# Folding the RMSNorms of a one-layer decoder step into the products before them

**Trace summary.** The page is one execution under the profiler, slowest core; times in us unless marked ns, Lnnn a source line. Parts: engine busy times, 40 slices in busy tenths (PEclk is TensorE's granted clock), DMA queues, the critical chain, the costliest instruction groups (busy, mean ns, idle before and its releaser), DMA issues.

```text
span 2881.0 us, 40660 instructions
## 1 busy us (share of the span) xinstructions
PE 2540.8 (88%) x16047; PEld 2390.4 (83%) x16047; DVE 1222.1 (42%) x2814; ACT 621.4 (22%) x1097; POOL 901.7 (31%) x557
## 2 busy tenths in 40 slices
PE   5999999999976889999797439788799999999996
PEld 3999999999975689999554326788699999999995
DVE  1322222222233889999754652343512322222224
ACT  4211111111013432322454204100411111111113
POOL 1623222222214113988000520422542222222220
PEclk6999999999987999999997657899899999999998
DMA  3111111111021124543241110610121111111101
GB/s 103 59 45 45 58 44 44 45 45 45 16 96 41 52 74 132 184 159 110 104 156 53 30 16 3 227 52 15 52 67 44 45 45 45 45 45 45 45 16 59
DMA packets 183645, 187.44 MB, mean 65 GB/s; under 512 B 18612, under 2 KB 164264, under 8 KB 180888
## 3 DMA queue, kind: packets, MB, share of 16 engines
q1 hardware_dynamic: 163432, 131.06, 15.3%
q0 software_dynamic: 2944, 35.65, 3.4%
q10 hardware_dynamic: 17120, 18.52, 1.9%
HBM read 157.99 MB, written 25.78 MB: 64 GB/s over the span
## 4 chain that ended last, share of the span: by engine, by line
PE 43%; DVE 11%; issue 8%; POOL 4%; ACT 3%; DMA 0%; SPq 0%; DVEq 0%; ACTq 0%; POOLq 0%
PE ps L232 17%; PE ps L248 9%; PE ps L1896 3%; PE ps L1882 3%; PE ps L606 3%; DVE x_T L788 3%; PE ps L897 1%; PE ps L1631 1%; PE ps L885 1%; DVE selection_moves L776 1%; POOL normed_split L110 1%; DVE x_T L1648 1%; PE ps L84 1%; ACT probs L975 1%; PE ps L910 1%
## 5 line engine op out<-in xcount | busy, mean ns | idle before, releaser
L232 PE MATMUL ps<-normed_split,f_weights_split 128*128 128x344 f32 x6336 | 1014.8, 322 | 25.2 <-issue 13.1
L232 PEld LDWEIGHTS ps<-normed_split,f_weights_split 128*128 128x128 f32 x6336 | 1009.8, 190 | 28.1 <-issue 14.5
L248 PE MATMUL ps<-f_hidden_split,f_down_split 128*128 128x344 f32 x3168 | 504.4, 320 | 11.9 <-issue 11.9
L248 PEld LDWEIGHTS ps<-f_hidden_split,f_down_split 128*128 128x128 f32 x3168 | 501.4, 189 | 12.5 <-issue 12.5
L279 DVE TENSOR_TENSOR f_hidden<-f_silu,ps 128x344 f32<-128x344 f32 x132 | 67.7, 513 | 875.4 <-PE ps L232 866.9
L606 PE MATMUL ps<-normed_split,in_weights_split 128*128 128x344 f32 (+1 forms) x2520 | 414.6, 326 | 22.1 <-POOL normed_split L110 13.6
L606 PEld LDWEIGHTS ps<-normed_split,in_weights_split 128*128 128x128 f32 (+1 forms) x2520 | 404.8, 190 | 28.9 <-POOL normed_split L110 14.3
L289 DVE SCALAR_TENSOR_TENSOR x_T<-ps,x_T 128x344 f32<-128x344 f32 x528 | 272.9, 517 | 231.8 <-PE ps L248 231.7
L196 POOL TENSOR_TENSOR f_hidden_split<-f_hidden,f_hidden_split 128x344 fp32r<-128x344 f32 x132 | 122.8, 930 | 593.2 <-DVE f_hidden_split L282 593.2
L202 POOL TENSOR_TENSOR f_down_split<-f_down_raw,f_down_split 128x1024 fp32r<-128x1024 f32 x44 | 104.3, 2390 | 436.2 <-ACT f_down_split L166 436.2
L188 POOL TENSOR_TENSOR f_weights_split<-f_weights_raw,f_weights_split 128x1024 fp32r<-128x1024 f32 x88 | 210.3, 2411 | 81.0 <-ACT f_weights_split L150 81.0
(11 more groups left out here) (317 smaller groups left out, 2268.4 us busy)
## 6 DMA issues: line engine op xcount, KB each, us to landing
f_weights_raw<-in_w_gate SPq DMA_DIRECT2D x44, 512.0 KB, 3.9
f_weights_raw<-in_w_up SPq DMA_DIRECT2D x44, 512.0 KB, 4.3
f_down_raw<-in_w_down SPq DMA_DIRECT2D x44, 512.0 KB, 3.5
in_weights_raw<-in_w_in SPq DMA_DIRECT2D x34, 512.0 KB, 3.9
gates_T<-projected ACTq DMA_DIRECT2D x16, 516.0 KB, 4.0
gates<-gates_T SPq DMA_DIRECT2D x16, 516.0 KB, 4.6
x_meanwhile<-x_T SPq DMA_DIRECT2D x1, 4128.0 KB, 14.7
x_T<-x_meanwhile SPq DMA_DIRECT2D x1, 4128.0 KB, 17.9
```

The source lines that it names most:

```text
L232: mm = nc.tensor.matmul(m.ps[:, NCH * half + c, :CH], m.wh[:, 2 * e + half, a, k * P:(k + 1) * P], m.xn[:, k, b, cols(c)], start=(k == 0 a ...
L248: mm = nc.tensor.matmul(m.ps[:, 6 + n % 2, :CH], m.dh[:, e, a, o * P:(o + 1) * P], m.hh[:, 2 * par + e, b, cols(c)], start=(e == 0 and t = ...
```

**Starting point.**

- median of 3 runs: 2874.92 us (2863.15 to 2882.35)
- the profiled execution's own time: 2882.76 us
- its span: 2881.0 us
- mean granted TensorE clock: 0.929
- TensorE matmul busy: 2540.8 us, 88%
- TensorE weight load busy: 2390.4 us, 83%
- VectorE busy: 1222.1 us, 42%
- ScalarE busy: 621.4 us, 22%
- GpSimd busy: 901.7 us, 31%

**Reference program.**

```python
def rmsnorm(x, g):
    xf = x.astype(jnp.float32)
    y = xf * lax.rsqrt(jnp.mean(xf * xf, axis=-1, keepdims=True) + NORM_EPS)
    return (y * g.astype(jnp.float32)).astype(x.dtype)

def swiglu(x, w_gate, w_up, w_down):
    return (jax.nn.silu(x @ w_gate) * (x @ w_up)) @ w_down
...
        x = x + 0.5 * swiglu(rmsnorm(x, g_ffn1[l]), w1_gate[l], w1_up[l], w1_down[l])
        h = rmsnorm(x, g_mix[l])
        b, t = x.shape[:2]
        q, k, v, qi, ki, wi, u, gates = jnp.split(h @ w_in[l], PROJ_SPLITS, axis=-1)
...
        merged = g_a * (o_a @ w_pa[l]) + g_b * (o_b @ w_pb[l])
        x = x + merged @ w_out[l]
        x = x + 0.5 * swiglu(rmsnorm(x, g_ffn2[l]), w2_gate[l], w2_up[l], w2_down[l])
...
    y_prompt = rmsnorm(xp, g_final)
    y_sample = rmsnorm(xs, g_final)
```

**Modification.** Each of the three later norms is taken into the last product of the stage before it. That product runs chunk by chunk (all 8 output tiles of 344 tokens, then the next 344), and the sums of squares, the scaling and the split of a chunk are issued between the products of the next. The first norm is computed on x as its rows land (token by token, with ScalarE's accumulated squares), and both normed and raw rows are transposed, most of them between the first gate and up products, which are ordered by chunk over two hidden tiles (`EARLY`). The first weights of a stage are loaded and split ahead of it, the split down and output weights get a second buffer, and TensorE's loop over the pairs is unrolled. The final rows are staged by ScalarE and VectorE, half each, in three buffers. The barriers around the norms go; three are left around attention and state space. Buffers get fixed addresses, so that those of one stage don't overlap what the one before still reads. At the projection, GpSimd issues its eight gathers of past index keys ahead of its part of the norm. The core of the diff:

```diff
+def norm_square(nc, act, m, s, n):
+
+    c, k = divmod(n, KD)
+    if n >= 3:
+        act.wait_ge(s.sum, s.was.sum + n - 2)
+    nc.scalar.activation(m.sg[:, n % 3, :], m.x[:, k, cols(c)], ACT.Square).then_inc(s.sq, 1)
+
+
+def norm_root(nc, act, m, s, c):
+    act.wait_ge(s.var, s.was.var + c + 1)
+    nc.scalar.activation(m.rstd[:, 1, :], m.rstd[:, 0, :], ACT.Sqrt).then_inc(s.std, 1)
+
+
+def norm_high(nc, act, m, s, n):
+    c, k = divmod(n, KD)
+    act.wait_ge(s.xn, s.was.xn + n + 1)
+    nc.scalar.activation(m.xn[:, k, 0, cols(c)], m.hf[:, n % 3, :], ACT.Copy).then_inc(s.hi, 1)
+
+
+def norm_sum(nc, pe, m, s, n):
+
+    c, k = divmod(n, KD)
+    pe.wait_ge(s.sq, s.was.sq + n + 1)
+    nc.tensor.matmul(m.ps[:, NCH + c, :CH], m.ones[:], m.sg[:, n % 3, :],
+                     start=(k == 0), stop=(k == KD - 1)).then_inc(s.sum, 1)
+
+
+def norm_variance(nc, dve, m, s, c):
+    dve.wait_ge(s.sum, s.was.sum + KD * (c + 1))
+    nc.vector.tensor_scalar(m.rstd[:, 0, :], m.ps[:, NCH + c, :CH], 1.0 / D, EPS, ALU.mult,
+                            ALU.add).then_inc(s.var, 1)
+
+
+def norm_inverse(nc, dve, m, s, c, scaled, was):
+
+    dve.wait_ge(s.std, s.was.std + c + 1)
+    if c:
+        dve.wait_ge(scaled, was + KD * c)
+    nc.vector.reciprocal(m.rstd[:, 2, :], m.rstd[:, 1, :]).then_inc(s.rs, 1)
+
+
+def norm_scaled(nc, dve, m, s, gain, n):
+    c, k = divmod(n, KD)
+    if k == 0:
+        dve.wait_ge(s.rs, s.was.rs + c + 1)
+    if n >= 3:
+        dve.wait_ge(s.lo, s.was.lo + n - 2)
+    nc.vector.scalar_tensor_tensor(out=m.hf[:, n % 3, :], in0=m.x[:, k, cols(c)],
+                                   scalar=gain[:, k:k + 1], in1=m.rstd[:, 2, :],
+                                   op0=ALU.mult, op1=ALU.mult).then_inc(s.xn, 1)
+
+
+def norm_low(nc, pool, m, s, n):
+    c, k = divmod(n, KD)
+    pool.wait_ge(s.hi, s.was.hi + n + 1)
+    nc.gpsimd.tensor_tensor(m.xn[:, k, 1, cols(c)], m.hf[:, n % 3, :],
+                            m.xn[:, k, 0, cols(c)].bitcast(F32), ALU.subtract).then_inc(s.lo, 1)
+
+
+N_X = NCH * KD
+SUM_LAG = 3
...
+def close_pe(last_product, summed):
+
+    for n in range(N_X + SUM_LAG):
+        if n < N_X:
+            last_product(n)
+        if n >= SUM_LAG:
+            summed(n - SUM_LAG)
+
+
+def close_dve(accumulate, variance, inverse, scaled):
+
+    for n in range(N_X):
+        accumulate(n)
         c, k = divmod(n, KD)
+        if c and k == 3:
+            variance(c - 1)
+        if n >= KD + 6:
+            scaled(n - KD - 6)
+        if c and k == 5:
+            inverse(c - 1)
+    scaled(N_X - KD - 6)
+    variance(NCH - 1)
+    for n in range(N_X - KD - 5, N_X - KD):
+        scaled(n)
+    inverse(NCH - 1)
+    for n in range(N_X - KD, N_X):
+        scaled(n)
+
+
+def close_act(x_is_final, square, root, high, aside=lambda n: None):
+
+    for n in range(N_X):
+        x_is_final(n)
+        square(n)
+        aside(n)
         c, k = divmod(n, KD)
+        if c and k == 4:
+            root(c - 1)
+        if n >= KD + 7:
+            high(n - KD - 7)
+    high(N_X - KD - 7)
+    root(NCH - 1)
+    for n in range(N_X - KD - 6, N_X):
+        high(n)
...
+def ffn_act_down(nc, act, m, s, p, par):
+    for e in range(2):
+        act.wait_ge(s.draw[e], s.was.draw + 16 * (p + 1))
+        if not (isinstance(p, int) and p < 2):
+            act.wait_ge(s.down, s.was.down + N_X * (p - 1))
+        nc.scalar.activation(m.dh[:, 2 * par + e, 0, :], m.dr[:, e, :], ACT.Copy).then_inc(s.dhi, 1)
+
...
+def ffn_pe(nc, pe, m, s, normed, sums_read, beside, banks_free, summed):
+
...
+            for half in range(2):
+                products(NCH * f + c, f, c, half)
+
+    def down_group(p, n, o, c):
+        if p or n >= 2:
+            pe.wait_ge(s.acc, s.was.acc + N_X * p + n - 1)
+        for e in range(2):
+            slot = 2 * (p % 2) + e
+            for t, (a, b) in enumerate(PASSES):
+                mm = nc.tensor.matmul(m.ps[:, 6 + n % 2, :CH], m.dh[:, slot, a, o * P:(o + 1) * P],
+                                      m.hh[:, slot, b, cols(c)],
+                                      start=(e == 0 and t == 0), stop=(e == 1 and t == 2))
+        mm.then_inc(s.down, 1)
+
+    def down(p):
         pe.wait_ge(s.hlo, s.was.hlo + NCH * (2 * p + 2))
         pe.wait_ge(s.dlo, s.was.dlo + 2 * p + 2)
+        if p == NPAIR - 1:
+            close_pe(lambda n: down_group(p, n, n % KD, n // KD), summed)
+        else:
+            for n in range(N_X):
+                down_group(p, n, n // NCH, n % NCH)
+
+    for j, (f, c) in enumerate(EARLY):
+        for half in range(2):
+            if c == 0:
+                pe.wait_ge(s.wlo, s.was.wlo + 2 * f + half + 1)
+            if half:
+                sums_read(j)
+            products(j, f, c, half)
+    gate_up(2)
+    gate_up(3)
+    banks_free()
+    down(0)
+    for p in range(1, NPAIR - 1):
+        gate_up(2 * p + 2)
+        gate_up(2 * p + 3)
+        down(p)
+    down(NPAIR - 1)
...
+    dve.wait_ge(s.hlo, s.was.hlo + NCH * NF)
+    close_dve(lambda n: accumulate(p, n, n % KD, n // KD), variance, inverse, scaled)
...
+            if c == 0:
+                pe.wait_ge(s.lo, 1)
+            products("ki", 0, c, lambda k: pe.wait_ge(s_norm.lo, s_norm.was.lo + KD * c + k + 1))
+            if c == 0:
+                pe.wait_ge(s.lo, 2)
+            pe.wait_ge(s_norm.var, s_norm.was.var + c + 1)
+            products("qi", 1, c)
+
     def unit(name, j, par, u):
...
+TURNS = ("n0", "r0", "n1", "r1", "n2") + tuple(TURN_BESIDE.values())
+NORMED_TURNS = [t for t in TURNS if t[0] == "n"]
+RAW_TURNS = [t for t in TURNS if t[0] == "r"]
+
...
+def in_sp(nc, sp, m, s, i, m_f, s_f, w_gate, w_up):
+    def block(b):
         src = i.x_prompt[b * P:(b + 1) * P, :] if b < NB else i.x_sample
+        if b >= 4:
+            sp.wait_ge(s.sq, b - 3)
+        sp.dma_start(m.xin[:block_rows(b), b, :], src).then_inc((s.x_in0, s.x_in1, s.x_in2, s.x_in3)[b % 4], 16)
+
+    def weights(f, half, raw):
+        w = (w_gate, w_up)[half].rearrange("(k p) n -> p k n", p=P)
+        if f:
+            sp.wait_ge(s_f.wraw[half], 16)
+        sp.dma_start(raw[:, half, :].rearrange("p (k n) -> p k n", k=KD),
+                     w[:, :, f * P:(f + 1) * P]).then_inc(s_f.wraw[half], 16)
+
+    sp.dma_start(m.grow1, i.gains[0].rearrange("(a n) -> a n", a=1)).then_inc(s.gain_in, 16)
+    block(0)
+    block(1)
+    weights(0, 0, m_f.wr)
+    block(2)
+    weights(0, 1, m_f.wr)
+    block(3)
+    weights(1, 0, m_f.dr)
+    block(4)
+    weights(1, 1, m_f.dr)
+    for b in range(5, NB + 1):
+        block(b)
...
+def in_rows(nc, dve, m, s, b):
+
+    rows = block_rows(b)
+    dve.wait_ge(s.sq, b + 1)
+    nc.vector.tensor_scalar(m.st[:rows, b, 1:2], m.st[:rows, b, 0:1], 1.0 / D, EPS, ALU.mult,
+                            ALU.add).then_inc(s.var, 1)
+    dve.wait_ge(s.std, b + 1)
+    nc.vector.reciprocal(m.st[:rows, b, 3:4], m.st[:rows, b, 2:3]).then_inc(s.rs, 1)
+    dve.wait_ge(s.rs, b + 1)
+    if b == 0:
+        dve.wait_ge(s.gains, 3)
+    if b >= 2:
+        dve.wait_ge(s.turned, 2 * TURNS.index(f"n{b - 2}") + 2)
+    nc.vector.scalar_tensor_tensor(out=m.xs[:rows, b % 2, :], in0=m.xin[:rows, b, :], scalar=m.st[:rows, b, 3:4],
+                                   in1=m.gb[:rows, :], op0=ALU.mult, op1=ALU.mult).then_inc(s.rows, 1)
...
+def fin_pe_rows(nc, pe, m, s, b):
+    rows = block_rows(b)
+    pe.wait_ge(s.y, KD * ((b * P + rows - 1) // CH + 1))
+    for h in range(2):
+        n = 2 * b + h
+        if n >= 3:
+            if (n - 3) % 2 == 0:
+                pe.wait_ge(s.staged, (n - 3) // 2 + 1)
+            else:
+                pe.wait_ge(s.kept_dve, NB + 1 + (n - 3) // 2 + 1)
+        for q in range(4):
+            mm = nc.tensor.transpose(m.ps[:rows, n % 3, q * P:(q + 1) * P],
+                                     m.yn[:, 4 * h + q, b * P:b * P + rows], m.ident[:])
+        mm.then_inc(s.back, 1)
...
+            def in_weights(n):
+                if n == 5:
+                    act.wait_ge(s_f1.dlo, s_f1.was.dlo + NF)
+                    proj_act_split(nc, act, m_mix, s_mix, 0, 0, IDX + IDX_HEADS)
+                if n == 6:
+                    proj_act_split(nc, act, m_mix, s_mix, 1, 1)
+
+            close_act(x_done(s_f1, N_X * LAST), lambda n: norm_square(nc, act, m_f, s_nm, n),
+                      lambda c: norm_root(nc, act, m_f, s_nm, c), lambda n: norm_high(nc, act, m_f, s_nm, n), in_weights)
+            proj_act(nc, act, m_mix, s_mix, s_io, o)
...
+            act.wait_ge(s_out.b, NCH * KD)
+            act.wait_ge(s_out.lo, KD)
+            for half in range(2):
+                ffn_act_split(nc, act, m_f, s_f2, 0, 0, half, False)
+            act.wait_ge(s_out.dlo, s_out.was.dlo + KD)
+            for half in range(2):
+                ffn_act_split(nc, act, m_f, s_f2, 1, 1, half, False)
+            act.wait_ge(s_out.mlo, NCH * KD)
+            close_act(x_done(s_out, N_X * 3), lambda n: norm_square(nc, act, m_f, s_f2, n),
```

(162 more changed lines are left out.)

897 lines of the change are left out of this document (457 added, 440 removed).

**After the run.** The kernel now needs 5.8% less time.

The changed kernel took 2708.1 us (median of 4 runs, 2704.29 to 2715.36), the kernel before 2875.68 us beside it: a ratio of 0.9425, 95% interval 0.9386 to 0.9464. The profiled execution took 2705.41 us, its span is 2703.5 us against 2881.0.

What follows compares the result with a forecast made beforehand. TensorE was taken to bound both feed-forwards and the norm to bound between stages. Gains of 45, 34, 22, 33 and 14 us summed to 148, giving 2727; the forecast was 2725 us, range 2690 to 2765.

Steps and rivals of the forecast that it cites:

- Start: Before feed-forward 1: rows normed on landing allow full pace from about 45 us instead of 77.5, a gain of 33 us.
- Output projection to feed-forward 2: Between these stages: of 40 us of norm some 7 stay, and two weight waits go; gain about 45 us.
- 3.8 us of sums: Norm ahead of feed-forward 2: sums take 3.8 of the some 7 us that the change leaves there.
- two waits for split output weights: Output projection: two waits of 6 to 8 us for split output weights go with the second buffer.
- Feed-forward 1 to the projection: Stretch of 96 us, some 36 for index key and query products: gain 34 us, the 5.97 us down-weight wait included.
- the gathers on GpSimd would hold the last product back: Ahead of the projection: gathers keep GpSimd until some 30 us into the last product, delaying the scaling and so the product.
- End: After feed-forward 2's last product, 44 us: two of three chunks normed by then; gain about 22 us with the 5.97 wait.
- Loop: TensorE's loop: 13.1 us of issue idle go with unrolling, a gain of about 14 us.
- The slower side: Instruction-supply stalls and engines holding each other up cost the feed-forwards more than norms give: 2910 us; slower by over 1%: 2%.

**Why the prediction was right, and where its steps missed.**

The time (2725 us, range 2690 to 2765) was forecast 17 us above the measured 2708.1, and the range held it. The main cause of the gain is that TensorE no longer waits where one stage ends and the next begins: the four places where a norm stood give 110 of the 177 us of span (32.4 at the start, 44.2, 26.0 and 7.5 at the other three). The other 67 us are almost all waits on split weights in the output projection and ahead of each last down product, and the loop of TensorE's program. With the three later norms put behind their products again and all else kept, the kernel lost 47 us; with one buffer for the split weights and their old order 58 us (27 of it the order's); with the loop 24 us; with all three 121 us. The 32.4 us at the start were read from the two traces, and no run undid them alone. The other 24 us or so (what the kernel with all three undone kept over the one before, 56 us without the attention stretch, less the start's) belong to the missing barriers, the early first weights and the chunk order of the first products; no run tells these three apart. In all of these parts a faster clock is included: over the stretches where a norm had stood at the start, ahead of the projection and ahead of feed-forward 2, the granted clock rose from 0.71, 0.81 and 0.84 to 1.00.

Point by point:

- *Start, 33 us:* measured 32.4. Full pace was forecast from about 45 us and came at 45.1.
- *Output projection to feed-forward 2, 45 us:* the step had two parts, and both sizes were off. "3.8 us of sums" took one matmul per sum; a sum is a float32 product of 0.58 us, 13.9 us for 24. So the boundary gave 26.0 us instead of 33. Against that, two waits for split output weights were counted, and there were four (7.86, 7.82, 7.82 and 5.97 us): the timeline had been read from 1960 us on. They, 29.5 us, and slower products behind them (24.4 us where the same product takes 23.2 after the change) gave 33.0 us. The cause was misnamed too: with a single buffer, but the weights split in the new order, that stretch took 168.6 us against 162.3 with both and 195.3 before. With the new order the second buffer removes only the last of the four; the first three splits waited for no buffer even where there was one and the old order. Two buffers with the old order were not run.
- *Feed-forward 1 to the projection, 34 us with the wait of 5.97, so 28:* measured 44.2 without it. The step that failed is that the gathers on GpSimd would hold the last product back. Of the 60 us that stood there besides the products, the forecast left 32, and 16 were left. GpSimd was free 26.5 us into the product (797.41 less 770.9), near the forecast 30. But the sums, which had been priced too low, stretch that product from 22.8 to 35.8 us, and TensorE waited only 0.57 and 0.27 us in it. That isn't the whole reason: with the sums in one float32r pass the same gathers did hold the product, for 2.52 us, and this boundary gained 0.7 us where the one ahead of feed-forward 2 gained 4.1. So the hold was worth some 3 us even then, and was priced too high by itself.
- *End, 22 us with the wait of 5.97:* measured 7.5 without it, half of the 16 expected. The sums take their 14 us here too. And in VectorE's program the first row copy stands behind work on the last chunk, so TensorE's transposes waited 6.75 us. VectorE's timeline of the changed kernel, last chunk:

```profile
2682.17 0.52 DVE L84 TENSOR_SCALAR rstd<-ps 128x344 f32<-128x344 f32 x1 [1.94 <-PE ps L78]
2682.61 2.52 DVE L2388 SCALAR_TENSOR_TENSOR final_normed<-x_T,gains,rstd 128x344 f32<-128x344 f32 x5
2685.22 2.30 DVE L93 RECIPROCAL rstd<-rstd 128x344 f32<-128x344 f32 x1
2687.56 0.58 DVE L2388 SCALAR_TENSOR_TENSOR final_normed<-x_T,gains,rstd 128x344 f32<-128x344 f32 x1
2688.06 0.68 DVE L2365 COPY final_rows<-ps 128x512 f32<-128x512 f32 x1
```

- *Loop, 14 us:* some 22 went with it (the two feed-forwards were 15.3 and 18.8 us shorter, 5.97 of each being the wait for down weights), and with the loop put back alone 24.4 came. The forecast took the idle charged to issue on one line of the page, 13.1 us. Behind most of the gaps the clock is lower too, and that part is in the busy time: with the loop put back 15.8 us were gaps and 7.6 slower products.
- *The slower side, 2910 us by instruction supply:* the unrolled program shows no such stall. The two feed-forwards ran their pairs in 725.8 us each, at the pace of 68.0 us per pair that the kernel before had between gaps.

That the time came near was in part luck, as the misses had both signs: some 7 us too much for the norm at feed-forward 2, 9 at the end; 19 too little in the output projection, 16 at the first boundary, 8 for the loop. The forecast gain was 150 us and the measured one 168 (177.5 by the profiled spans).

**What to carry to other kernels.**

Price a norm that moves under a product by the engine's time for its reduction in the type that it has: here a float32 sum cost some 3.6 times a float32r one, and the closings paid 14 us each. List every wait of the same kind over the whole stage before saying which buffer is to blame: here the order in which a helper engine prepares weights gave 27 us with one buffer, a second buffer 31 more, and the order takes no memory. Where several engines hand work to each other and TensorE is made faster, read how far behind the next engine is first: 30 us off TensorE's path, by sums in one float32r pass, gave 10.

**What the runs showed of the hardware.**

A gap can cost more than its length. With TensorE's loop put back it stood 2.44 to 2.98 us between two rounds; behind four of the six gaps the next 288 matmuls took 1.4 to 2.9 us longer, behind the other two 0.1, and behind the first gap the granted clock was 0.73 over 4 us. The page "Advanced Engine Details and Errata" of the Trainium skill, section "Control Flow Timing", has a branch at about 51 ns and a compare-and-branch at about 108 ns. The gap measured here at a round's end is over twenty times that, so what else goes on there stays open; the measurement decides.

The clock's return after low activity varies from run to run, and whole times with it. In the state space stage TensorE runs the same 32 groups after it stood 34 us, worked 7.00 and stood 15.1. In the changed kernel's timeline a group takes 1.22 us, and from the eleventh on 0.79 and 0.71:

```profile
1647.07 1.23 PE L1736 MATMUL ps<-state_to_output,chunk_states 64*128 64x128 f32 x8
1648.22 0.79 PE L1733 MATMUL ps<-input_to_output,samples_attention 128*128 128x128 f32 x4
1648.94 0.71 PE L1736 MATMUL ps<-state_to_output,chunk_states 64*128 64x128 f32 x8
```

In the kernel with one buffer for the split weights and the old order, whose program is the same there, no group got faster, and the 32 took 36.9 us instead of 25.8. Busy times by stretches, first of the changed kernel, then of that one:

```profile
1622.00:1647.00 25.00, 10.31 (x52) 8.36 (x52) 15.17 (x31) 0.26 (x1) 0.00 (x0) 0.50 0.00 1
1647.00:1672.00 25.00, 22.71 (x305) 19.42 (x304) 4.85 (x8) 10.39 (x15) 0.00 (x0) 0.90 0.00 1
```

```profile
1627.80:1652.80 25.00, 9.90 (x76) 8.24 (x74) 16.26 (x31) 0.00 (x0) 0.00 (x0) 0.50 0.00 1
1652.80:1677.80 25.00, 25.00 (x132) 20.29 (x132) 3.86 (x6) 3.68 (x6) 0.00 (x0) 0.50 0.00 1
```

The granted clock is 0.50, the 1.2 GHz level, where the other kernel has 0.90, most of it at 2.4 GHz. Over the eight profiles, one of each kernel, the faster pace came after 3, 4, 10, 14 and 20 groups, and in three of them, the kernel before among these, not within the 32. Attention and state space together ranged from 860.9 to 882.0 us, with the same work in them; these groups are 11 of the 13.3 us by which they were longer in the one-buffer kernel. The page "TensorE: Matmul & The Clock Gate" of the Trainium skill, section "What's actually happening", says that the array is throttled by default and that activity releases it. The rows of the changed kernel agree; in the other TensorE was busy for all 25.00 us of a stretch and the clock stayed at 0.50, and there the measurement decides. What made the difference stays open.
